# Weight chunks in indirect pairs that skip the odd cores, and outer-block products by groups

**Profiler page.** How to read it: one execution, slowest core, us unless ns; L and a number is a source line. 1 busy time by engine, 2 the same in 40 slices (tenths; PEclk the granted TensorE clock), 3 DMA queues, 4 the chain that set the end, 5 groups by cost and what they waited for, 6 DMA issues and landing times.

```text
span 724.5 us, 7006 instructions; the slowest of 8 cores (663.1 to 724.5 us)
## 1 busy us (share of the span) xinstructions
PE 595.8 (82%) x2072; PEld 277.4 (38%) x2072; DVE 524.7 (72%) x1231; ACT 199.7 (28%) x437; POOL 268.8 (37%) x248
## 2 busy tenths in 40 slices
PE   8999999997699999778687877878987676667675
PEld 4555666775356644223222222222444231111111
DVE  5654788995977879696877778656236779777665
ACT  6444596752131313002020202001232130202001
POOL 0120000003544455454453635437223556535430
PEclk9999999999799999999999999999999798866667
DMA  8999999998999999999999999999996999999995
GB/s 266 338 294 292 360 330 294 328 334 279 402 420 422 421 422 421 420 422 421 420 422 422 422 419 422 423 420 419 419 401 250 416 422 421 422 420 422 420 422 214
DMA packets 46742, 277.54 MB, mean 383 GB/s; under 512 B 5584, under 2 KB 5888, under 8 KB 20080
## 3 DMA queue, kind: packets, MB, share of 16 engines
q0 software_dynamic: 32928, 228.58, 77.4%
q1 hardware_dynamic: 13776, 48.52, 20.3%
HBM read 276.82 MB, written 0.26 MB: 382 GB/s over the span
## 4 chain that ended last, share of the span: by engine, by line
PE 36%; DMA 33%; DVE 18%; issue 7%; ACT 3%; POOL 2%; SPq 0%; DVEq 0%; POOLq 0%; ACTq 0%
DMA uv<-experts,expert 29%; PE ps L1304 9%; DVE gain L898 5%; PE ps L1129 4%; PE ps L1130 3%; PE ps L1131 3%; PE ps L1163 3%; PE ps L1199 3%; DMA raw<-held,held_row 3%; PE ps L1310 2%; DVE w_lo L723 2%; DVE diag L920 2%; PE ps L1242 2%; PE ps L1186 1%; DMA raw<-stream 1%
## 5 line engine op out<-in xcount | busy, mean ns | idle before, releaser
L432 POOL DMA_INDIRECT uv<-experts,expert x188 | 226.1, 1203 | 241.6 <-PE ps L1304 138.6
L1304 PE MATMUL ps<-uv,diag 128*128 128x512 f32 x512 | 248.4, 615 | 58.0 <-DVE diag L920 57.3
L898 DVE CUSTOM_DVE_ANT_0 gain<-uv,h_sb 128x1024 f32<-128x1024 f32 x192 | 234.6, 1222 | 56.0 <-DMA uv<-experts,expert 55.7
L1304 PEld LDWEIGHTS ps<-uv,diag 128*128 128x128 f32 x512 | 90.5, 191 | 198.3 <-DVE diag L920 131.3
L1310 PE MATMUL ps<-uv,diag 128*64 128x512 f32 x256 | 98.2, 867 | 50.0 <-DVE diag L920 49.7
L548 ACT ACTIVATE act_v<-dot 128x1 f32<-128x1 f32 x192 | 38.8, 202 | 360.9 <-DVE dot L898 360.8
L723 DVE TENSOR_TENSOR w_lo<-raw,w_hi 128x1024 fp32r<-128x1024 f32 x72 | 85.6, 1219 | 33.6 <-ACT w_hi L496 33.2
L496 ACT ACTIVATE w_hi<-raw 128x1024 fp32r<-128x1024 f32 x72 | 75.5, 1059 | 53.3 <-PE ps L1163 22.5
L920 DVE TENSOR_SCALAR diag<-ident,act_v,gate 128x128 f32<-128x128 f32 x128 | 45.2, 353 | 35.1 <-ACT act_v L548 35.0
L1310 PEld LDWEIGHTS ps<-uv,diag 128*64 128x64 f32 x256 | 16.4, 172 | 126.7 <-DVE diag L920 123.4
L1129 PE MATMUL ps<-w_hi,hT_hi 128*128 128x512 f32 x96 | 40.8, 425 | 1.8 <-DVE hT_lo L752 1.8
(11 more groups left out here) (244 smaller groups left out, 567.6 us busy)
## 6 DMA issues: line engine op xcount, KB each, us to landing
raw<-stream SPq DMA_DIRECT2D x88, 512.0 KB, 16.1
gb<-ln_gb POOLq DMA_DIRECT2D x8, 384.0 KB, 9.2
uv<-experts,expert POOLq DMA_INDIRECT x188, 16.6
keys<-keys POOLq DMA_DIRECT2D x1, 1024.0 KB, 10.9
keys<-keys SPq DMA_DIRECT2D x1, 1024.0 KB, 10.2
ws_rows<-ws_rows POOLq DMA_DIRECT2D x1, 768.0 KB, 15.2
x_sb<-x_win SPq DMA_DIRECT2D x1, 512.0 KB, 4.6
ws<-ws POOLq DMA_DIRECT2D x1, 512.0 KB, 8.8
```

Source lines behind the costliest of these rows:

```text
L432: pool.indirect_dma_start(uv[:, n % UV, :], None, a[f"experts{layer}"], bass.IndirectOffsetOnAxis(expert[:, s:s + 1], 0), bounds_check=EXP ...
L898: nc.vector.tensor_tensor_reduce(gain[:], uv[:, r, 0:D], h[:], 1.0, 0.0, ALU.mult, ALU.add, dot[:, s:s + 1]).then_inc(dot_done, 1)
L1304: mm = nc.tensor.matmul(ps[:, ACC + half, :], diag[:, at_diag, :], uv[:, r, D + half * HALF:D + (half + 1) * HALF], start=s == 0, stop=last)
```

**Timings so far.**

| | before |
|---|---|
| time, median of 3 runs | 727.2 us |
| profiled execution | 726.28 us |
| span of the slowest core (core 4) | 724.5 us |
| spans of the even cores | 723.7 to 724.5 us |
| spans of the odd cores | 663.1 to 665.7 us |
| TensorE busy | 595.8 us (82%) |
| VectorE busy | 524.7 us (72%) |
| moved by the core | 277.54 MB, mean 383 GB/s |
| chain by engine | PE 36%, DMA 33%, DVE 18%, issue 7% |

**Reference program.**

```python
def gmlp_mixer(h, w_in, b_in, ln_g, ln_b, w_s, b_s, w_out, b_out):
    z = jax.nn.gelu(h @ w_in + b_in, approximate=False)      # 1024 -> 6144
    u, v = jnp.split(z, 2, axis=-1)                          # 3072 each
    v = layernorm(v, ln_g, ln_b)
    ...                                                      # mixing of tokens per group, chunk-causal
    return (u * sv) @ w_out + b_out                          # 3072 -> 1024

def peer_ffn(h, w_query, b_query, sub_keys, u_table, v_table):
    ...                                                      # 8 heads pick 16 of 16384 experts per token
    u_sel = jnp.take(u_table, eb, axis=0)
    v_sel = jnp.take(v_table, eb, axis=0)
    act = jax.nn.gelu(jnp.einsum('td,tkd->tk', xb, u_sel), approximate=False) * gb
    return jnp.einsum('tk,tkd->td', act, v_sel)

def reference(x, ...):
    for layer in range(2):
        h = rmsnorm(x, norm_mix_g[layer])
        x = x + (gmlp_mixer if layer == 0 else swa_mixer)(h, ...)
        h = rmsnorm(x, norm_ffn_g[layer])
        x = x + peer_ffn(h, ...)
    return rmsnorm(x, norm_out_g)
```

**Change tried.** Chunks from the 19th on no longer come by a plain transfer of SyncE but two at a time by an indirect transfer that GpSimd starts, with row numbers that are out of bounds on odd cores, so that nothing is moved there. The plain constants' transfers go from GpSimd's queue to SyncE's. In the v block a group's outer products come after its four chunks' split products instead of after each chunk's; the ring of split chunks is freed by a semaphore of its own (`win_done`). The bias rows and their selectors are padded from 64 (and 32) to 128 rows. Odd cores are given zeros for every input but five. The pair numbers are made at the start of the kernel and not in the expert stage.

```diff
+FIRST = RAW
+PAIRS_IN = (CHUNKS - FIRST) // 2
+PAIRS_EARLY = (HELD_BACK - FIRST) // 2
...
+        def chunk_in(eng, n):
+            if n < FIRST:
+                eng.wait_ge(raw_in[n], DONE)
+            else:
+                eng.wait_ge(pair_in[n % RAW // 2], DONE * ((n - FIRST) // RAW + 1))
...
-            for n in range(HELD_BACK):
+            for n in range(FIRST):
                 if n == AHEAD:
-                    for copy in range(2):
-                        sp.dma_start(bias_rows[copy * BIAS_ROWS:(copy + 1) * BIAS_ROWS, :], a["bias_rows"]).then_inc(
-                            bias_rows_in, DONE)
+                    sp.dma_start(pair_at[:], a["pair_at"]).then_inc(pair_at_in, DONE)
+                    sp.dma_start(bias_rows[:], a["bias_rows"]).then_inc(bias_rows_in, DONE)
                     sp.dma_start(token_sum[:], a["token_sum"]).then_inc(token_sum_in, DONE)
-                held = n - RAW
-                if AT_U <= held < SPLITS:
-                    sp.wait_ge(lo_done, held + 1)
-                elif held >= 0:
-                    sp.wait_ge(pe_done, held + 1)
-                sp.dma_start(raw[:, n % RAW, :], a["stream"][n]).then_inc(raw_in[n % RAW], DONE)
+                sp.dma_start(raw[:, n, :], a["stream"][n]).then_inc(raw_in[n], DONE)
...
+            def pair(k):
+                n = FIRST + 2 * k
+                held = n + 1 - RAW
+                if AT_U <= held < SPLITS:
+                    pool.wait_ge(lo_done, held + 1)
+                else:
+                    pool.wait_ge(pe_done, held + 1)
+                pool.indirect_dma_start(raw[:, n % RAW:n % RAW + 2, :].rearrange("p a d -> p (a d)"), None, a["pairs"],
+                                        bass.IndirectOffsetOnAxis(pair_row[:, k:k + 1], 0),
+                                        bounds_check=PAIRS_IN * P - 1, oob_is_err=False).then_inc(
+                    pair_in[n % RAW // 2], DONE)
...
+            pool.wait_ge(pair_row_done, 1)
+            for k in range(PAIRS_EARLY):
+                pair(k)
             for s in range(SLOTS[0] - SPLIT):
                 gather(0, s)
...
             def split_hi(n):
-                act.wait_ge(raw_in[n % RAW], DONE * (n // RAW + 1))
-                if n >= RING:
+                chunk_in(act, n)
+                if RING <= n < AT_U + RING:
+                    act.wait_ge(win_done, n - RING + 1)
+                elif n >= RING:
                     act.wait_ge(pe_done, n - RING + 1)
...
                     win_products(n, q, bank)
-                    if n < EXT_AFTER:
-                        continue
-                    if n == EXT_AFTER:
-                        pe.wait_ge(hT_ext_done, 1)
-                        for before in range(EXT_AFTER):
-                            ext_products(before, before, bank + 1).then_inc(pe_done, 1)
-                    mm = ext_products(n, q, bank + 1)
+                if g == 0:
+                    pe.wait_ge(own_sum_r_done, 1)
+                    pe.wait_ge(bias_lo_done, 1)
+                    pe.wait_ge(hT_ext_done, 1)
+                add_bias(ps[:, bank, :], ROW_V + g)
+                for q in range(PER_GROUP):
+                    mm = ext_products(AT_V + PER_GROUP * g + q, q, bank + 1)
                     if q == PER_GROUP - 1:
-                        if g == 0:
-                            pe.wait_ge(own_sum_r_done, 1)
-                            pe.wait_ge(bias_lo_done, 1)
-                        add_bias(ps[:, bank, :], ROW_V + g)
                         mm = ext_bias(g, bank + 1)
                     mm.then_inc(pe_done, 1)
...
-        maps.append(everyone | {k: np.ascontiguousarray(v) for k, v in mine.items()})
+        mine = everyone | {k: np.ascontiguousarray(v) for k, v in mine.items()}
+        if twin:
+            kept = ("role", "pair_at", "ident", "experts0", "experts1")
+            mine = {k: v if k in kept else np.zeros_like(v) for k, v in mine.items()}
+        maps.append(mine)
```

More of the change, by code:

```diff
@@ L81 @@
 HELD_BACK = AT_AQ
-HELD_PAIRS = (CHUNKS - HELD_BACK) // 2
 RAW = 18
+FIRST = RAW
+PAIRS_IN = (CHUNKS - FIRST) // 2
+PAIRS_EARLY = (HELD_BACK - FIRST) // 2
 RING = 5
 AHEAD = 4
-EXT_AFTER = 3
 LOADS_AFTER = 12
@@ L135 @@
 OWN_OUT, OWN_TURN, OWN_TURNED, OWN_SCORE, OWN_SCORED = 1, 2, 3, 4, 5
-CONSTS = 5
+CONSTS = 4
 ATT_ROWS = 5
@@ L213, in build @@
         diag = take("diag", [P, DIAGS, P])
-        bias_hl = take("bias_hl", [2 * BIAS_ROWS, HALF], F32R)
+        bias_hl = take("bias_hl", [P, HALF], F32R)
         expert = take("expert", [P, PEER_HEADS * TOPK], U32)
@@ L239, in build @@
         role = take("role", [P, 2])
-        held_at = take("held_at", [P, HELD_PAIRS])
-        held_row = take("held_row", [P, HELD_PAIRS], U32)
+        pair_at = take("pair_at", [P, PAIRS_IN])
+        pair_row = take("pair_row", [P, PAIRS_IN], U32)
         h0 = region(11 * KB)
@@ L285, in build @@
             e0, e0 + 12 * KB, ("x_ext", [P, HALF], F32), ("h_ext", [P, HALF], F32),
-            ("bias_rows", [2 * BIAS_ROWS, HALF], F32), ("xT", [P, DC, P], F32),
+            ("bias_rows", [P, HALF], F32), ("xT", [P, DC, P], F32),
             ("ext_rstd", [P, EXT], F32), ("ext_ssq", [P, 1], F32))
@@ L315, in build @@
         tail_set = sem("tail_set")
-        held_row_done = sem("held_row_done")
-        held_in = [sem(f"held_in{s}") for s in range(RAW // 2)]
+        win_done = sem("win_done")
+        gain1_in = sem("gain1_in")
+        pair_at_in = sem("pair_at_in")
+        pair_row_done = sem("pair_row_done")
+        pair_in = [sem(f"pair_in{s}") for s in range(RAW // 2)]
         x_in = [sem("x_in_win"), sem("x_in_ext")]
@@ L381, in _ @@
                     sp.dma_start(token_sum[:], a["token_sum"]).then_inc(token_sum_in, DONE)
-                held = n - RAW
-                if AT_U <= held < SPLITS:
-                    sp.wait_ge(lo_done, held + 1)
-                elif held >= 0:
-                    sp.wait_ge(pe_done, held + 1)
-                sp.dma_start(raw[:, n % RAW, :], a["stream"][n]).then_inc(raw_in[n % RAW], DONE)
+                sp.dma_start(raw[:, n, :], a["stream"][n]).then_inc(raw_in[n], DONE)
+            sp.wait_ge(hi_done, LOADS_AFTER)
@@ new lines, in _ @@
+            for to, name in ((iota, "iota"), (role, "role"), (sink, "sink"), (q_bias, "q_bias")):
+                sp.dma_start(to[:], a[name]).then_inc(const_in, DONE)
+            for to, name in ((ws, "ws"), (ws_ext, "ws_ext"), (bs, "bs")):
+                sp.dma_start(to[:], a[name]).then_inc(ws_in, DONE)
+            sp.wait_ge(tail_set, 1)
+            sp.dma_start(ws_rows[:], a["ws_rows"]).then_inc(ws_rows_in, DONE)
+            sp.dma_start(gain[:], a["ffn0"].partition_broadcast(P)).then_inc(gain_in, DONE)
@@ new lines, in _ @@
+            for i, g in enumerate(GROUP_ORDER):
+                if i >= GB:
+                    sp.wait_ge(us_done, i - GB + 1)
+                sp.dma_start(gb[:, i % GB, :, :].rearrange("p a c -> p (a c)"),
+                             a["ln_gb"][g].partition_broadcast(P)).then_inc(gb_in[i % GB], DONE)
+            sp.wait_ge(sv_done, SG_GROUPS)
+            sp.dma_start(keys[:], a["keys"][0]).then_inc(keys_in, DONE)
+            sp.wait_ge(x_added, HALVES)
+            for to, name in ((copies, "copies"), (aq_bias, "aq_bias"), (out_bias_q, "out_bias_q"), (kv_bias, "kv_bias"),
+                             (gain_q, "gain_q")):
+                sp.dma_start(to[:], a[name]).then_inc(att_rows_in, DONE)
@@ L391, in _ @@
+            for to, name in ((att_bias, "rel_bias"), (mask, "mask")):
+                sp.dma_start(to[:], a[name]).then_inc(att_bias_in, DONE)
             sp.wait_ge(score_mm, PEER_HEADS)
@@ L467, in _ @@
             gather_halves(0)
[L469 to L478, removed]
+            for k in range(PAIRS_EARLY, PAIRS_IN):
+                pair(k)
+                if k == PAIRS_EARLY + RAW // 2 - 1:
                     pool.wait_ge(dot_done, SLOTS[0])
-                    pool.dma_start(gain[:, 0:QUARTER], a["ffn1_q"]).then_inc(gain_in, DONE)
+                    pool.dma_start(gain[:, 0:QUARTER], a["ffn1_q"]).then_inc(gain1_in, DONE)
             for s in range(SLOTS[1] - SPLIT):
@@ L583, in _ @@
             split_hi(3)
-            act.wait_ge(bias_rows_in, 2 * DONE)
-            nc.scalar.activation(bias_hl[:], bias_rows[0:2 * BIAS_ROWS, :], ACT.Copy).then_inc(bias_hi_done, 1)
+            act.wait_ge(bias_rows_in, DONE)
+            nc.scalar.activation(bias_hl[:], bias_rows[:], ACT.Copy).then_inc(bias_hi_done, 1)
             def gelu_v(g):
@@ L913, in experts @@
                             [P, LOGITS, P]), ALU.add).then_inc(mask_added, 1)
-                        nc.vector.tensor_copy(held_row[:], held_at[:]).then_inc(held_row_done, 1)
                     dve.wait_ge(gelu_done, s0 + s + 1)
@@ L940, in _ @@
             evict_hT_lo(0)
-            nc.vector.tensor_tensor(own_sum_r[0:2 * BIAS_ROWS, :], ident[0:2 * BIAS_ROWS, 0:BIAS_ROWS],
```

(34 more changed lines are left out.)

**Effect.** Run time went down by 1.0%.

The kernel takes 719.95 us (median of 10 runs) where the kernel before takes 727.03 us beside it: a ratio of 0.9899, with a 95% interval of 0.9872 to 0.9926. In some executions of each kernel the cores of a die show a lower granted clock and a longer time; comparisons leave those out, and where every execution of a variant was so, only its cores at the usual clock (about 0.93) are read.

The account below looks back on a forecast made before the run. TensorE was taken to bound the input block, and bytes at 421 GB/s an even core's DMA from 180 us. 727.2 us less 5.6 us for the order gave 721.6, with a little lost at the head 721.8 us; range 718.5 to 725.3.

Parts of the forecast that it names:

- The switches between kinds of products cost 1.12 us a group: V block: grouping outer products after four chunks' split products saves 1.12 us per group, 5.6 us over five groups.
- Padded biases stream the same columns: Biases of the input block: padded rows stream the same columns; no gain was counted for them.
- The first group may wait up to 1 us for its bias: Head of the v block: first group asks for its bias some 3.6 us earlier, may wait up to 1 us.
- The lighter traffic of the odd cores buys the even cores almost nothing: Input block: TensorE is the limit, so less odd-core traffic gains almost nothing; from 180 us odd cores already moved nothing.
- the seam to the gathers: After the input block: routing, gathers and output block keep their lengths and start 5.6 us earlier.
- the order in full: V block: new order of products gains 1.12 us in each of five groups, 5.6 us of the kernel.
- The strongest way to worse: U and output blocks: GpSimd's pair transfers come late, eating the 5.6 us; time 730 us; chance of slower 0.07.

**Why the prediction was right on the time and wrong on one half of the cause.**

The change brought the kernel from 727.03 to 719.95 us; the forecast was 721.8 us, in a range of 718.5 to 725.3, and faster.

**The main cause** has two parts that need each other. TensorE is the limit of the v block, and with the outer block's products gathered behind a group's four chunks, and the biases padded, a group takes 9.93 us instead of 11.42: the v block ends 5.5 to 6.9 us earlier on the even cores. And because the odd cores no longer move their chunks, the even cores' loads come in time and are done when the gathers start earlier. With the order alone put back the kernel took 726.6 us, no different from before (ratio 0.9992, 0.9963 to 1.0021): the missing traffic by itself buys nothing. With the odd cores' traffic put back, the kernel took 725.1 us, against 719.6 us on the same chip with only their data put back: about 5 of the 7 us are lost again.

The spans of the even cores say it more steadily than the kernel's time, which is that of the slowest core. The last column is what such a core moved in its first 200 us, by the windows of the profiled executions:

| what the kernel has | odd cores load | v group | mean span of the even cores | first 200 us |
|---|---|---|---|---|
| before | yes | 11.42 us | 724.3 us | 320 GB/s |
| new order, unpadded biases | yes | 10.27 us | 720.5 us | 329 GB/s |
| new order, padded biases | yes | 9.93 us | 720.6 us | 330 GB/s |
| all of the change but the order | no | 11.44 us | 724.0 us | 322 GB/s |
| all but the padding | no | 10.27 us | 719.7 us | 331 GB/s |
| the change | no | 9.93 us | 717.0 us | 336 GB/s |

With the loads of the odd cores in place the gain stays near 4 us, whether a group takes 10.27 or 9.93 us (720.5 and 720.6; 719.9 us with real data too); without them it goes on to 7 us. The second row loads by plain transfers and the third by indirect pairs, so the form of the transfer is not what limits them.

**"The switches between kinds of products cost 1.12 us a group"** was right. It was computed from a u group, 32 outer products in a row and the outer bias. With the biases unpadded the group measured 10.27 us against 11.42, a saving of 1.15 us.

**"Padded biases stream the same columns"**, and so bring nothing, was a missed term. In the new order the bias takes 0.23 us instead of 0.42 and the outer bias 0.43 instead of 0.58, about 0.35 us a group; with the biases unpadded the kernel took 722.7 us. In the old order the padding saved nothing (a group at 11.44 us), since there the bias stands between products of the other kind anyway. What sets the price is the neighbour, not the number of rows alone.

**"The first group may wait up to 1 us for its bias"** was right: TensorE waited 0.6 us for it, and on core 4 the second group starts at 24.83 us instead of 24.26.

**"The lighter traffic of the odd cores buys the even cores almost nothing"** is the step that failed. For the v and u blocks and the output block it held only in part: with the traffic back, the transposes for routing start at 158.22 us on core 2, with it gone at 158.43, but on two of the four even cores late chunks hold up TensorE, and the transposes start 2.2 and 3.9 us later. With the new order and plain loads at 10.27 us a group TensorE did not wait for chunks in the v block on any even core.

It was wrong at the seam to the gathers. The forecast held that the routing and gathers would start as much earlier as the products, and that from there on only bytes count. But the bytes ahead of the gathers count too. Core 2 moved, before the change, 312 GB/s for 80 us, 315 for 80 us, 342 for 10 us and 217 for 10 us, 55.8 MB, ahead of 180 us, and was idle for a third of the last ten only. The new order asks for the first expert about 7 us earlier, when those loads, made while the twin loads as much, are not yet done: with the traffic back the DMA share stays at 0.99 up to the gathers, the third gather takes 11.63 us from issue to landing, and the first three dot products start 1.2 to 2.2 us late. From there to about 520 us the DMA engines are full (421 to 422 GB/s in either kernel), so what is lost at the start never comes back. The table bears that out: from 320 to 336 GB/s over 200 us is 3.2 MB, by this sum 7.6 us at 421 GB/s, where 7.3 us were measured; with the traffic back it is 330 GB/s, by the same sum 4.8 us, where 3.7 us were measured. What makes up the last microsecond there is not shown. With the odd cores silent, core 2 moves 326 and 347 GB/s in the two stretches of 80 us and is idle for a third of the time from 150 to 170 us.

The Trainium skill, "Perfetto Trace Analysis", section "Roofline", gives about 358 GB/s as a core's share when both cores of a pair load, and about 435 GB/s as the ceiling of one alone. Here core 2 moves 312 to 342 GB/s beside a loading twin and 421 to 422 GB/s alone: the same picture, a little lower.

**How near the number came is in part luck.** The forecast counted 5.6 us for the order in full and nothing for the traffic. With the kernel before and only the new order and the odd cores' zeros, their loads kept, it took 724.0 us (ratio 0.9956, 0.9939 to 0.9974): some 3 of the 5.6 us. With the traffic gone and the biases still unpadded it took 722.7 us (0.9942, 0.9904 to 0.9981), and the padding brought the rest, which with the traffic in place it does not. Two terms put at nothing, traffic and padding, supplied what the order alone did not pay, and 1.9 us more.

**The strongest way to worse**, late pair transfers that eat the gain and make 730 us, did not happen in the change itself. ScalarE waited for chunks for 18.1 us instead of 2.1 on core 4, in 12 pieces, 3.7 us at the longest, and the groups still follow each other at 9.93 us; all of it was for the first 18 chunks, which come by plain transfers, and none for a pair. The lighter traffic has its part in that: from 100 to 160 us a pair on core 0 landed 8.9 us after its issue (median), with the odd cores' traffic back 28.2 us after it, and there ScalarE waited 7.3 us for pairs. Where core 4's chain leaves TensorE, in the u block, it is for the splits and the norm of v on VectorE (w_lo and v_win), and that keeps the u block at 24.26 us against 24.75.

**The zeros** have no part in it: with the real data of the odd cores back, the kernel took 718.7 and 719.6 us. Why two variants had a lower clock on a die in all their executions stays open; one of them, measured again on the same chip, took 724.6 us.

**What to carry to other kernels.**

Order matmuls by kind: a run of products of one shape pays for the switch once, and a small product in between is cheapest when it has its neighbours' shape. When a stage is made faster, add up what the DMA engines must have moved before the next stage that they limit; if they are busy right up to it, the gain ends there. Loads of cores whose results nobody uses are not free for their twin, even where the profile before the change shows no wait for them.

**What the runs showed of the hardware that was not expected.**

The way back from the outer products (64 columns), or from a bias of 64 rows, to a full split product costs TensorE 0.20 us (0.43 instead of 0.23), whichever it came from, and a bias padded with zeros to 128 rows is faster than one of 64 (0.23 against 0.42 us) where its neighbours are full. Two gains that are nothing (0.9992, the missing traffic with the padding) and small (0.9956, the order) alone made 0.9899 together, because each is limited by what the other removes.
